# Retention V and gate weights as half-depth tiles of 512 columns, and the group norm's reciprocal root as a power on GpSimd

## The chip, the cores and the metric

The program runs on the eight cores of one Trainium2 chip. Each core takes one of the eight sequences of the batch and all the weights; the cores exchange nothing. The metric is the device time of the slowest core, in microseconds (us). TensorE's granted clock is at one of two levels, 1.2 or 2.4 GHz; the views print it as a share of 2.4 GHz.

## The reference, cut to what matters

The trunk has two layers. The first is a mixer of a gated convolution and a gated linear recurrence, the second is multi-scale retention; each is followed by a feed-forward block (FFN), and a last norm ends it. The change touches the retention layer:

```
proj = hn @ odd_w_in                       # hn: 2048 x 1024
q, k, v, g = split(proj)                   # 1024, 1024, 2048, 2048 columns; 4 heads
q, k = rotary(q, pos), rotary(k, pos) * 256 ** -0.5
# per head, in 16 chunks of 128 rows: q, k 256 wide, v, g 512 wide
o = (q k^T * D) v + (q * gamma^(i+1)) S    # D: decayed causal mask
S = gamma^128 * S + (k * gamma^(127-i))^T v
y = (o - mean(o)) * rsqrt(var(o) + 1e-6) * norm_w * silu(g)
h = h + y @ odd_w_out
```

The kernel keeps o without the row factor gamma^(i+1), which cancels in the norm apart from the epsilon. The kernel before computes rsqrt(var * gamma^(2i+2) + eps) * gamma^(i+1).

## The kernel before, in words

One list of steps (`program_steps`) is written out by hand, and each engine walks it in order and emits its own part of each step, so the list sets the order on every engine. Semaphores (`Signal`) join the engines; PSUM's eight banks are handed out by `Banks`: `take` makes TensorE wait until the bank's last user has released it.

The weights come through a ring of 12 tiles in SBUF, 512 KB each in the host's tiling, loaded by GpSimd's DMA queue at the `used` steps. An "in" tile holds all 8 depth blocks of 256 columns; a "half" tile, used so far by the first layer's V and gate alone (`hi`, `hg`), holds 4 depth blocks of 512 columns.

The retention layer goes head by head. Per head there are 8 `rotary` steps (q and k, four groups of 512 rows), and then 19 iterations over the 16 chunks, in a pipeline of four steps: `ret_flip` of chunk i-3 (four transposes of y), `ret_in` of chunk i (V into bank 0 and gate into bank 1, the transposes of k into bank 7, the scores into bank 6), the first half of `ret_out` of chunk i-3 (bank 5), `ret_mix` of chunk i-1 (output into bank 2, state update into banks 3 and 4), and the second half of `ret_out` of chunk i-3 (bank 5 again). In `ret_in`, V and gate are each made in two halves of 256 columns, 8 matmuls a half, with the 128-row block of hn as the stationary operand (`project`, L503).

In `ret_mix` VectorE takes statistics of the output (L1046, L1048), makes the variance plus epsilon (L1050), updates the state in two instructions (L1062, L1058 in the first chunk), waits for ScalarE's square root (L828), takes the reciprocal (L1065), multiplies by the row factor (L1067), and makes y1 (L1073), which releases bank 2. GpSimd makes the scaled state in bf16 (L1181) and y (L1184); in `ret_in` it multiplies the gate by the norm weight (L1175), after ScalarE's Silu (L823). VectorE's addition into h (L842) releases bank 5, and it stands behind the whole `ret_mix` in VectorE's order for the second half of `ret_out`.

During head 3, from iteration 5 on, the FFN's norm is made beside it: a square sum on ScalarE (L733), a root and a scaling on GpSimd (L1103, L1105 which is a power, L1122), eight transposes on TensorE (L509) from iteration 8 on, into banks 6 and 7 by turns, and their copy into hnT by VectorE (L862), which stands ahead of `ret_in` in VectorE's order.

Of the kernel before, what the change touches and what calls it, by code (L numbers as in the profile page):

```python
# [9 lines left out]
AF = mybir.ActivationFunctionType  # L10
# [3 lines left out]
KD = 8  # L14
# [25 lines left out]
def weight_schedule():  # L40
    L = []

    def in_tile(tag, name, pieces):
        L.append((tag, "in", name, pieces))

    def out_tile(tag, name, r0):
        L.append((tag, "out", name, r0))

    def half_tile(tag, name, k0, c0):
        L.append((tag, "half", name, (k0, c0)))  # L50

    for cp in range(2):
        for i, nm in enumerate("abc"):
            in_tile((nm, cp), ("even_w_in", 0), [(i * 512 + cp * 256, 256)])
    out_tile(("eo", 0), ("even_w_out", 0), 0)
    out_tile(("eo", 1), ("even_w_out", 0), 256)
    for hh in range(4):
        in_tile(("qf", hh), ("even_w_in", 0), [(1536 + hh * 128, 128), (2048 + hh * 128, 128)])
    for i in range(2):
        half_tile(("hi", i), ("even_w_in", 0), i * 4, 2560)  # L60
    for i in range(2):
        half_tile(("hg", i), ("even_w_in", 0), i * 4, 3072)
    out_tile(("eo", 2), ("even_w_out", 0), 512)
    out_tile(("eo", 3), ("even_w_out", 0), 768)

    def ffn(l):
        for grp in ffn_groups():
            for jp in grp:
                in_tile(("ffg", l, jp), ("ffn_w_in", l), [(jp * 256, 256)])
                in_tile(("ffu", l, jp), ("ffn_w_in", l), [(FF + jp * 256, 256)])  # L70
            for jp in grp:
                out_tile(("ffo", l, jp), ("ffn_w_out", l), jp * 256)

    ffn(0)
    for hh in range(4):
        in_tile(("rq", hh), ("odd_w_in", 0), [(hh * 256, 256)])
        in_tile(("rk", hh), ("odd_w_in", 0), [(1024 + hh * 256, 256)])
        in_tile(("rv", hh, 0), ("odd_w_in", 0), [(2048 + hh * 512, 256)])
        in_tile(("rv", hh, 1), ("odd_w_in", 0), [(2048 + hh * 512 + 256, 256)])
        in_tile(("rg", hh, 0), ("odd_w_in", 0), [(4096 + hh * 512, 256)])  # L80
        in_tile(("rg", hh, 1), ("odd_w_in", 0), [(4096 + hh * 512 + 256, 256)])
        out_tile(("ro", hh, 0), ("odd_w_out", 0), hh * 512)
        out_tile(("ro", hh, 1), ("odd_w_out", 0), hh * 512 + 256)
    ffn(1)
    return L
# [259 lines left out]
def emit(values):  # L345
# [97 lines left out]
    def sig(name):  # L443
        return Signal(nc, name, values)
# [10 lines left out]
    gsum_ok, gexp_ok, kt_ok, qt_ok, gate_ok = sig("gsum_ok"), sig("gexp_ok"), sig("kt_ok"), sig("qt_ok"), sig("gate_ok")  # L455
    head_sq, head_rs, st_ok, gwn_ok, zero_ok = sig("head_sq"), sig("head_rs"), sig("st_ok"), sig("gwn_ok"), sig("zero_ok")
    rope_dve, rope_sin = sig("rope_dve"), sig("rope_sin")
    rot_in, rot_ok, gs_ok, var_ok, sd_ok = sig("rot_in"), sig("rot_ok"), sig("gs_ok"), sig("var_ok"), sig("sd_ok")
    stb_ok, ys_ok, rs_ok, ot_ok = sig("stb_ok"), sig("ys_ok"), sig("rs_ok"), sig("ot_ok")
    bk = Banks(nc, values)  # L460
    w_done = {}
# [22 lines left out]
    def tensor_program(eng):  # L484
# [12 lines left out]
            rot["any"] += 1  # L497
            return (rot["any"] - 1) % 8

        def project(out, lhs, rhs, use=None):  # L500
            n = len(lhs)
            for i in range(n):
                mm = eng.matmul(out, lhsT=lhs[i], rhs=rhs[i], start=i == 0, stop=i == n - 1)  # L503
            if use is not None:
                bk.fill(mm, *use)

        def flip(out, src, n, use):
            for k in range(n):
# [10 lines left out]
        for s in order:  # L519
# [141 lines left out]
            elif s[0] == "ret_in":  # L661
                _, hh, t = s
                tsl = slice(t * 128, (t + 1) * 128)
                g = t // TPG
                for nm, tag, b in (("rV", "rv", 0), ("rG", "rg", 1)):
                    p = bk.take(pe, b, nm, hh, t)
                    for i in range(2):
                        pe.wait_ge(*w_at((tag, hh, i)))
                        w_done[(tag, hh, i)] = (nm, hh, t)
                        project(p[:, i * 256:(i + 1) * 256], hn_rows(t), [w_cols((tag, hh, i))[:, k, :] for k in range(KD)],  # L670
                                (nm, hh, t) if i == 1 else None)
                pt = bk.take(pe, 7, "rk_flip", hh, t)[:, 0:128].bitcast(BF16)
                pe.wait_ge(rot_ok, rot_ok.at(hh, "k", g, 1))
                for a in range(2):
                    tr = eng.transpose(out=pt[:, a * 128:(a + 1) * 128], in_=kT[:, a, tsl], identity=ident[:])
                bk.fill(tr, "rk_flip", hh, t)
                ps = bk.take(pe, 6, "r_scores", hh, t)
                project(ps[:, 0:128], [kT[:, a, tsl] for a in range(2)], [qT[:, a, tsl] for a in range(2)], ("r_scores", hh, t))
            elif s[0] == "ret_mix":
                _, hh, t = s  # L680
                tsl = slice(t * 128, (t + 1) * 128)
                po = bk.take(pe, 2, "r_o", hh, t)
                pe.wait_ge(*bk.freed("r_scores", hh, t))
                pe.wait_ge(*bk.freed("rV", hh, t))
                if t > 0:
                    pe.wait_ge(stb_ok, stb_ok.at(hh, t - 1))
                mm = eng.matmul(po[:, :], lhsT=sT2[t % 2], rhs=V_sb[t % 2], start=True, stop=t == 0)  # L687
                if t > 0:
                    for a in range(2):
                        mm = eng.matmul(po[:, :], lhsT=qT[:, a, tsl], rhs=stb[(t - 1) % 2][:, a, :], start=False, stop=a == 1)  # L690
                bk.fill(mm, "r_o", hh, t)
                if t < T - 1:
                    pe.wait_ge(*bk.freed("rk_flip", hh, t))
                    for a in range(2):
                        pkv = bk.take(pe, 3 + a, "r_kv", hh, t, a)
                        mm = eng.matmul(pkv[:, :], lhsT=ki_sb[t % 2][:, a * 128:(a + 1) * 128], rhs=V_sb[t % 2], start=True, stop=True)  # L696
                        bk.fill(mm, "r_kv", hh, t, a)
            elif s[0] == "ret_flip":
                _, hh, t = s
                pt = bk.take(pe, 6, "ry_flip", hh, t)[:, 256:512].bitcast(BF16)  # L700
                pe.wait_ge(ys_ok, ys_ok.at(hh, t))
                flip(pt, y_sb[t % 3], 4, ("ry_flip", hh, t))
            elif s[0] == "ret_out":
                _, hh, t, half = s
                p = bk.take(pe, 5, "ret_out", hh, t, half)
                pe.wait_ge(*bk.freed("ry_flip", hh, t))
                for i in range(2):
                    pe.wait_ge(*w_at(("ro", hh, i)))
                    w_done[("ro", hh, i)] = ("ret_out", hh, t, half)
                project(p[:, :], [yT[t % 2][:, j, :] for j in range(4)],  # L710
                        [w_rows(("ro", hh, j // 2))[:, j % 2, half * 512:(half + 1) * 512] for j in range(4)],
                        ("ret_out", hh, t, half))

    def scalar_program(eng):
# [11 lines left out]
        for s in order:  # L726
# [89 lines left out]
            elif s[0] == "ret_in":  # L816
# [4 lines left out]
                if (hh, t) >= (0, 2):  # L821
                    act.wait_ge(ys_ok, ys_ok.at(hh if t >= 2 else hh - 1, (t - 2) % T))
                bk.release(eng.activation(out=gsb[t % 2], in_=bk.of("rG", hh, t)[:, :], func=AF.Silu, scale=1.0), "rG", hh, t)  # L823
            elif s[0] == "ret_mix":
                _, hh, t = s
                bn = bnst[t % 2]
                act.wait_ge(var_ok, var_ok.at(hh, t))
                sd_ok.mark(eng.activation(out=bn[:, 10:11], in_=bn[:, 10:11], func=AF.Sqrt, scale=1.0), hh, t)  # L828
            elif s[0] == "ret_flip":
                _, hh, t = s  # L830
                act.wait_ge(*bk.filled("ry_flip", hh, t))
# [4 lines left out]
    def vector_program(eng):  # L836
# [20 lines left out]
        for s in order:  # L857
# [183 lines left out]
            elif s[0] == "ret_mix":  # L1041
# [5 lines left out]
                dve.wait_ge(dve_step, dve_step.n)  # L1047
                dve_step.mark(eng.bn_aggr(out=bn[:, 8:10], in_=bn[:, 0:6]))  # L1048
                dve.wait_ge(dve_step, dve_step.n)
                var_ok.mark(eng.tensor_scalar(out=bn[:, 10:11], in0=bn[:, 9:10], scalar1=rvec[:, 4 + hh:5 + hh], scalar2=EPS, op0=ALU.mult, op1=ALU.add), hh, t)  # L1050
                if t < T - 1:
                    for a in range(2):
                        dve.wait_ge(*bk.filled("r_kv", hh, t, a))
# [7 lines left out]
                            dve.wait_ge(stb_ok, stb_ok.at(hh, t - 1))  # L1061
                            up = eng.scalar_tensor_tensor(out=Ur[:, a, :], in0=Ur[:, a, :], scalar=gC, in1=pkv[:, :], op0=ALU.mult, op1=ALU.add)  # L1062
                        bk.release(up, "r_kv", hh, t, a)
                dve.wait_ge(sd_ok, sd_ok.at(hh, t))
                dve_step.mark(eng.reciprocal(out=bn[:, 11:12], in_=bn[:, 10:11]))  # L1065
                dve.wait_ge(dve_step, dve_step.n)
                dve_step.mark(eng.tensor_scalar(out=bn[:, 11:12], in0=bn[:, 11:12], scalar1=rvec[:, hh:hh + 1], scalar2=None, op0=ALU.mult))  # L1067
                dve.wait_ge(dve_step, dve_step.n)
                if t > 0:
                    dve.wait_ge(ys_ok, ys_ok.at(hh, t - 1))  # L1070
                else:
# [16 lines left out]
    def pool_program(eng):  # L1088
# [19 lines left out]
        for s in order:  # L1108
# [67 lines left out]
            elif s[0] == "ret_mix":  # L1176
                _, hh, t = s
                gC = (1.0 - 2.0 ** (-5 - hh)) ** 128
                if t < T - 1:
                    pool.wait_ge(*bk.freed("r_kv", hh, t, 1))  # L1180
                    stb_ok.mark(eng.tensor_scalar(out=stb[t % 2], in0=Ur[:, :, :], scalar1=gC, scalar2=1.0, op0=ALU.mult, op1=ALU.mult), hh, t)  # L1181
# [47 lines left out]
def make_consts():  # L1229
# [9 lines left out]
    for hh in range(4):  # L1239
        gam = 1.0 - 2.0 ** (-5 - hh)  # L1240
        kinv = gam ** (-(j + 1.0)) * (256 ** -0.5)
        rm[:, hh, :] = (j[:, None] <= j[None, :]) * kinv[:, None]
        rv[:, hh] = gam ** (j + 1.0)
        rv[:, 4 + hh] = gam ** (2 * (j + 1.0))
        rv[:, 8 + hh] = kinv
    c["c_rmask"] = rm.reshape(128, 512).astype(np.float32)
    c["c_rvec"] = rv.astype(np.float32)
# [47 lines left out]
```

## Time and profile before

| what | us |
|---|---|
| median of 3 runs | 2024.84 (2023.35 to 2025.0) |
| the profiled execution's own time | 2021.49 |
| its span, slowest core (core 4) | 2019.9 |
| spans of the eight cores | 2011.8 to 2019.9 |
| TensorE busy | 1829.8 (91%) |
| VectorE, ScalarE, GpSimd busy | 1025.0, 603.4, 602.2 |

The span runs from the first to the last instruction of the slowest core; the execution's own time has 1.6 us around it, and the median is 3.4 us above that one execution. A timeline row gives the start, the length from the first start to the last end, the engine, the line, the operation, the names and the count, and in brackets the engine's idle time ahead of it with what ended it. TensorE's rows are pipelined: a matmul's length holds its drain, so the next one starts before it ends. Some matmul records are missing.

### The profile page before, as it was taken

What the parts mean: (1) busy time and instruction counts of PE and PEld (TensorE: products, weight loads), DVE (VectorE), ACT (ScalarE), POOL (GpSimd) and SP (SyncE); (2) the same over time, 40 slices, a digit from 0 to 9 for tenths busy, and PEclk for the clock granted to TensorE, in tenths of its full rate; (3) what the DMA queues carried; (4) which work ended last, traced back from release to release, by engine and by line L of the source; (5) the groups of instructions that cost most, each with busy time, mean ns of one, the idle gap of its engine ahead of it and who ended that gap; (6) DMA issues with size and microseconds to landing.
All of it is one profiled execution on the core that took longest, in us unless ns stands there. A gap on an engine that the chain in (4) does not pass through costs nothing.

```text
span 2019.9 us, 30505 instructions; the slowest of 8 cores (2011.8 to 2019.9 us)
## 1 busy us (share of the span) xinstructions
PE 1829.8 (91%) x10025; PEld 959.2 (47%) x10216; DVE 1025.0 (51%) x1972; ACT 603.4 (30%) x1034; POOL 602.2 (30%) x756
## 2 busy tenths in 40 slices
PE   5997788799999999998989979978877999999998
PEld 2443344444444444446636636645643444444443
DVE  3764355535343342576766756756664242413328
ACT  3234455410101101215614624623652101010113
POOL 5213445610000000365545546546544000000002
PEclk9998888999999999999989989989987999999999
DMA  9305002052222222130041041031003212122004
GB/s 216 90 1 84 1 1 43 1 89 38 39 40 50 36 41 48 22 53 12 1 70 21 1 68 22 1 62 39 2 1 63 36 28 42 25 49 42 1 1 167
DMA packets 23769, 83.15 MB, mean 41 GB/s; under 512 B 2880, under 2 KB 3136, under 8 KB 23616
## 3 DMA queue, kind: packets, MB, share of 16 engines
q0 software_dynamic: 16704, 60.82, 18.2%
q1 hardware_dynamic: 6624, 20.26, 3.0%
q8 instruction: 87, 1.43, 0.3%
q14 instruction: 66, 0.54, 0.1%
q10 hardware_dynamic: 288, 0.10, 0.0%
HBM read 133.60 MB, written 8.39 MB: 70 GB/s over the span
## 4 chain that ended last, share of the span: by engine, by line
PE 80%; issue 7%; DVE 6%; DMA 3%; ACT 3%; POOL 1%; SPq 0%; DVEq 0%; ACTq 0%; POOLq 0%; another core or an unknown queue 0%
PE pm L503 75%; DMA h<-x 2%; DVE h L842 2%; PE pm L509 2%; PE pm L690 1%; PE pm L696 1%; DVE hnT L862 1%; DMA wring<-wtiles 1%; DVE arena L1046 1%; PE pm L687 1%; POOL arena L1136 1%; ACT arena L764 0%; PE pm L576 0%; ACT arena L799 0%; PE pm L575 0%
## 5 line engine op out<-in xcount | busy, mean ns | idle before, releaser
L503 PE MATMUL pm<-hnT,wring 128*128 128x512 bf16 x3886 | 870.4, 383 | 14.3 <-DVE hnT L862 10.1
L503 PEld LDWEIGHTS pm<-hnT,wring 128*128 128x128 bf16 x3968 | 390.1, 99 | 482.1 <-issue 27.9
L503 PE MATMUL pm<-wring,arena 128*128 128x512 bf16 x2076 | 507.7, 392 | 95.0 <-DVE h L842 39.4
L842 DVE TENSOR_TENSOR h<-pm,h 128x512 f32<-128x512 f32 x448 | 306.2, 689 | 195.2 <-PE pm L503 194.2
L503 PEld LDWEIGHTS pm<-wring,arena 128*128 128x128 bf16 x2176 | 206.5, 99 | 348.7 <-issue 137.0
L964 DVE TENSOR_TENSOR arena<-pm,arena 128x512 bf16<-128x512 f32 x176 | 121.8, 692 | 462.3 <-PE pm L503 459.3
L503 PE MATMUL pm<-wring,hnT 128*128 128x256 bf16 (+1 forms) x2299 | 310.8, 295 | 13.1 <-DMA wring<-wtiles 7.0
L806 ACT ACTIVATE arena<-pm 128x512 f32<-128x512 f32 x176 | 105.1, 597 | 726.6 <-PE pm L503 726.6
L1096 POOL DMA_DIRECT2D wring<-wtiles x116 | 63.2, 554 | 706.2 <-PE pm L503 674.1
L503 PEld LDWEIGHTS pm<-wring,hnT 128*128 128x128 bf16 x2304 | 227.8, 101 | 76.8 <-issue 27.8
L1175 POOL TENSOR_TENSOR arena<-arena 128x512 f32<-128x512 f32 x64 | 81.3, 1270 | 140.3 <-ACT arena L823 140.3
L733 ACT ACTIVATE junk<-h 128x1024 bf16<-128x1024 f32 x80 | 84.1, 1052 | 88.9 <-DVE h L842 57.9
L823 ACT ACT_TABLE_LOAD x59 | 75.7, 1283 | 116.7 <-POOL arena L1184 106.3
L1184 POOL TENSOR_TENSOR arena<-arena 128x512 bf16<-128x512 f32 x64 | 81.1, 1267 | 71.3 <-DVE arena L1073 71.3
L862 DVE TENSOR_TENSOR hnT<-pm,cpk 128x1024 bf16<-128x1024 bf16 x64 | 77.6, 1218 | 30.3 <-PE pm L509 30.2
L828 ACT ACT_TABLE_LOAD x60 | 77.0, 1283 | 36.9 <-DVE arena L1050 36.7
L819 ACT ACTIVATE arena<-pm 128x512 bf16<-128x512 f32 x64 | 38.0, 593 | 158.2 <-PE pm L503 158.1
L1122 POOL TENSOR_SCALAR xn<-h,nst 128x1024 bf16<-128x1024 f32 x64 | 71.5, 1118 | 23.6 <-POOL nst L1105 14.2
L1103 POOL TENSOR_SCALAR nst<-nst 128x1 f32<-128x1 f32 x80 | 16.2, 202 | 205.5 <-ACT junk L733 202.8
L1181 POOL TENSOR_SCALAR arena<-arena 128x1024 bf16<-128x1024 f32 x60 | 62.6, 1043 | 35.1 <-DVE arena L1062 29.6
L1062 DVE SCALAR_TENSOR_TENSOR arena<-arena,pm 128x512 f32<-128x512 f32 x112 | 72.0, 684 | 1.9 <-issue 0.4
L509 PE MATMUL pm<-ident,xn 128*128 128x128 bf16 x512 | 41.6, 229 | 25.8 <-POOL xn L1122 22.6
(113 smaller groups left out, 1362.1 us busy)
## 6 DMA issues: line engine op xcount, KB each, us to landing
wring<-wtiles POOLq DMA_DIRECT2D x116, 512.0 KB, 7.7
h<-x SPq DMA_DIRECT2D x16, 512.0 KB, 34.1
out<-arena SPq DMA_DIRECT2D x16, 512.0 KB, 2.7
xn<-positions SPq DMA_DIRECT2D x4, 256.0 KB, 4.4
arena<-ret_norm_w SPq DMA_DIRECT2D x4, 256.0 KB, 3.1
arena<-norm_final_w SPq DMA_DIRECT2D x1, 512.0 KB, 6.2
smask<-c_smask SPq DMA_DIRECT2D x1, 256.0 KB, 39.6
arena<-hgrn_norm_w SPq DMA_DIRECT2D x1, 256.0 KB, 27.3
```

The source lines that it names most:

```text
L503: mm = eng.matmul(out, lhsT=lhs[i], rhs=rhs[i], start=i == 0, stop=i == n - 1)
L509: tr = eng.transpose(out=out[:, k * 128:(k + 1) * 128], in_=src[:, k * 128:(k + 1) * 128], identity=ident[:])
L733: sq = eng.activation(out=junk[:], in_=h[:, t, :], func=AF.Square, scale=1.0, accum_out=nst[:, t:t + 1])
L806: si = eng.activation(out=sgt[it % 2], in_=bk.of("ffg", l, gi, c, g)[:, 0:GS], func=AF.Silu, scale=1.0)
L823: bk.release(eng.activation(out=gsb[t % 2], in_=bk.of("rG", hh, t)[:, :], func=AF.Silu, scale=1.0), "rG", hh, t)
L828: sd_ok.mark(eng.activation(out=bn[:, 10:11], in_=bn[:, 10:11], func=AF.Sqrt, scale=1.0), hh, t)
L842: bk.release(eng.tensor_tensor(out=hs, in0=bk.of(*use)[:, :], in1=hs, op=ALU.add), *use)
L862: to = eng.tensor_tensor(out=hnT[:, :, t * 128:(t + 1) * 128], in0=pt, in1=nw[p].unsqueeze(2).to_broadcast([128, KD, 128]), op=ALU.mult)
L964: up = eng.tensor_tensor(out=aT[:, c, g * GS:(g + 1) * GS], in0=bk.of(*use)[:, 0:GS], in1=sgt[i2], op=ALU.mult)
L1062: up = eng.scalar_tensor_tensor(out=Ur[:, a, :], in0=Ur[:, a, :], scalar=gC, in1=pkv[:, :], op0=ALU.mult, op1=ALU.add)
L1175: gs_ok.mark(eng.tensor_tensor(out=gsb[t % 2], in0=gsb[t % 2], in1=rnw, op=ALU.mult), hh, t)
L1184: ys_ok.mark(eng.tensor_tensor(out=y_sb[t % 3], in0=y1, in1=gsb[t % 2], op=ALU.mult), hh, t)
```

## The change

The host cuts each head's V and gate weights into half tiles, and the kernel makes V and gate by 8 matmuls of 512 columns each, where it made 16 of 256. The square root on ScalarE, and VectorE's reciprocal and row factor, go; GpSimd makes the power -0.5 in one instruction, ahead of the scaled state in its order, and VectorE's y1 waits for that.

```
-        in_tile(("rv", hh, 0), ("odd_w_in", 0), [(2048 + hh * 512, 256)])
-        in_tile(("rv", hh, 1), ("odd_w_in", 0), [(2048 + hh * 512 + 256, 256)])
-        in_tile(("rg", hh, 0), ("odd_w_in", 0), [(4096 + hh * 512, 256)])
-        in_tile(("rg", hh, 1), ("odd_w_in", 0), [(4096 + hh * 512 + 256, 256)])
+        for i in range(2):
+            half_tile(("rv", hh, i), ("odd_w_in", 0), i * 4, 2048 + hh * 512)
+        for i in range(2):
+            half_tile(("rg", hh, i), ("odd_w_in", 0), i * 4, 4096 + hh * 512)
...
# TensorE, ret_in
                     for i in range(2):
                         pe.wait_ge(*w_at((tag, hh, i)))
                         w_done[(tag, hh, i)] = (nm, hh, t)
-                        project(p[:, i * 256:(i + 1) * 256], hn_rows(t), [w_cols((tag, hh, i))[:, k, :] for k in range(KD)],
-                                (nm, hh, t) if i == 1 else None)
+                    project(p[:, :], hn_rows(t), [w_half((tag, hh, k // 4))[:, k % 4, :] for k in range(KD)], (nm, hh, t))
...
# ScalarE, ret_mix
-                act.wait_ge(var_ok, var_ok.at(hh, t))
-                sd_ok.mark(eng.activation(out=bn[:, 10:11], in_=bn[:, 10:11], func=AF.Sqrt, scale=1.0), hh, t)
...
# VectorE, ret_mix
-                var_ok.mark(eng.tensor_scalar(out=bn[:, 10:11], in0=bn[:, 9:10], scalar1=rvec[:, 4 + hh:5 + hh], scalar2=EPS, op0=ALU.mult, op1=ALU.add), hh, t)
+                var_ok.mark(eng.tensor_scalar(out=bn[:, 10:11], in0=bn[:, 9:10], scalar1=rvec[:, 4 + hh:5 + hh], scalar2=None, op0=ALU.add), hh, t)
...
-                dve.wait_ge(sd_ok, sd_ok.at(hh, t))
-                dve_step.mark(eng.reciprocal(out=bn[:, 11:12], in_=bn[:, 10:11]))
-                dve.wait_ge(dve_step, dve_step.n)
-                dve_step.mark(eng.tensor_scalar(out=bn[:, 11:12], in0=bn[:, 11:12], scalar1=rvec[:, hh:hh + 1], scalar2=None, op0=ALU.mult))
-                dve.wait_ge(dve_step, dve_step.n)
+                dve.wait_ge(rstd_ok, rstd_ok.at(hh, t))
...
# GpSimd, ret_mix, ahead of the scaled state
+                bn = bnst[t % 2]
+                pool.wait_ge(var_ok, var_ok.at(hh, t))
+                rstd_ok.mark(eng.tensor_tensor(out=bn[:, 11:12], in0=bn[:, 10:11], in1=nst[:, 62:63], op=ALU.pow), hh, t)
...
# the host's constants
-        rv[:, hh] = gam ** (j + 1.0)
-        rv[:, 4 + hh] = gam ** (2 * (j + 1.0))
+        rv[:, 4 + hh] = EPS * gam ** (-2 * (j + 1.0))
```

## Rows read from the trace of the kernel before

**Rows 1.** The page: the chain that ended last, share by engine.
```profile
PE 80%; issue 7%; DVE 6%; DMA 3%; ACT 3%; POOL 1%; SPq 0%; DVEq 0%; ACTq 0%; POOLq 0%; another core or an unknown queue 0%
```

**Rows 2.** From head 1 to 2: us, busy PE, PEld, DVE, ACT, POOL, clock, DMA.
```profile
1175.00:1233.00 58.00, 47.82 (x232) 23.41 (x236) 31.63 (x84) 6.00 (x10) 32.02 (x45) 0.85 0.45 76
```

**Rows 3.** Groups by line and form: busy us, mean ns, idle before with releasers.
```profile
L503 PE MATMUL pm<-wring,hnT 128*128 128x256 bf16 x2048 | 242.8, 278 | 5.5 <-DVE arena L1021 4.9 <-ACT arena L823 0.6
...
L828 ACT ACT_TABLE_LOAD x60 | 77.0, 1283 | 36.9 <-DVE arena L1050 36.7
L823 ACT ACT_TABLE_LOAD x59 | 75.7, 1283 | 116.7 <-POOL arena L1184 106.3 <-PE pm L503 10.3
```

**Rows 4.** Timeline of a plain step of head 1.
```profile
1103.18 0.70 DVE L1046 BATCH_NORM_STATS2 arena<-pm 128x6 f32<-128x512 f32 x1
...
1104.25 1.27 POOL L1175 TENSOR_TENSOR arena<-arena 128x512 f32<-128x512 f32 x1 [2.11 <-ACT arena L823]
1104.28 0.21 DVE L1050 TENSOR_SCALAR arena<-arena 128x1 f32<-128x1 f32 x1
...
1104.46 3.66 PE L503 MATMUL pm<-wring,hnT 128*128 128x256 bf16 x32
1104.52 1.28 DVE L1062 SCALAR_TENSOR_TENSOR arena<-arena,pm 128x512 f32<-128x512 f32 x2
...
1106.83 0.81 DVE L1073 TENSOR_SCALAR arena<-pm,arena 128x512 f32<-128x512 f32 x1 [0.18 <-DVE arena L1067]
1107.56 0.68 DVE L842 TENSOR_TENSOR h<-pm,h 128x512 f32<-128x512 f32 x1
...
1108.07 0.28 PE L503 MATMUL pm<-arena 128*128 128x128 bf16 x2
...
1108.35 0.56 PEld L503 LDWEIGHTS pm<-wring,arena 128*128 128x128 bf16 x4 [0.19 <-issue]
1108.60 0.81 PE L503 MATMUL pm<-wring,arena 128*128 128x512 bf16 x3 [0.26 <-issue]
...
1109.24 0.38 PE L687 MATMUL pm<-arena 128*128 128x512 bf16 x1
...
1110.16 0.70 DVE L1046 BATCH_NORM_STATS2 arena<-pm 128x6 f32<-128x512 f32 x1
```

**Rows 5.** Timeline of TensorE in the first layer: V and gate from half tiles.
```profile
382.63 3.63 PE L503 MATMUL pm<-wring,hnT 128*128 128x512 bf16 x16
```

**Rows 6.** The line of the norm's power: ns min/median/max, first and last start.
```profile
L1105 POOL TENSOR_TENSOR nst<-nst x80: 547/548/1065, 13.5 to 2014.6; 128x1 f32<-128x1 f32 x80
```

**Rows 7.** Timeline of TensorE in the first steps of head 1.
```profile
1080.87 0.38 PE L687 MATMUL pm<-arena 128*128 128x512 bf16 x1 [0.80 <-DVE arena L1073]
...
1094.65 0.81 PE L503 MATMUL pm<-wring,arena 128*128 128x512 bf16 x3 [1.17 <-DVE h L842]
```

**Rows 8.** Timeline of VectorE and TensorE at the end of head 1.
```profile
1178.60 1.86 PE L503 MATMUL pm<-wring,arena 128*128 128x512 bf16 x4 [3.86 <-DVE h L842]
...
1182.92 0.21 DVE L1050 TENSOR_SCALAR arena<-arena 128x1 f32<-128x1 f32 x1
...
1184.47 0.81 DVE L1073 TENSOR_SCALAR arena<-pm,arena 128x512 f32<-128x512 f32 x1 [0.18 <-DVE arena L1067]
...
1186.13 1.86 PE L503 MATMUL pm<-wring,arena 128*128 128x512 bf16 x4 [3.32 <-DVE h L842]
```

**Rows 9.** Timeline of TensorE in head 3: waits for the copy of the norm.
```profile
1440.88 0.27 PE L675 MATMUL pm<-ident,arena 128*128 128x128 bf16 x2 [1.06 <-DVE hnT L862]
...
1449.35 0.59 PE L509 MATMUL pm<-ident,arena 128*128 128x128 bf16 x4 [4.77 <-DVE hnT L862]
```

**Rows 10.** Busy time by steps of head 3, columns as in rows 2.
```profile
1434.44:1442.91 8.47, 7.34 (x62) 5.18 (x61) 6.49 (x14) 6.29 (x10) 6.73 (x8) 1.00 0.01 3
1442.91:1457.62 14.71, 9.88 (x62) 6.62 (x61) 6.49 (x14) 5.41 (x8) 5.19 (x6) 0.77 0.00 1
...
1510.67:1525.63 14.96, 10.13 (x62) 6.67 (x61) 6.50 (x14) 5.41 (x8) 5.29 (x6) 0.77 0.00 1
```

More of the change, by code:

```diff
@@ L457, in emit @@
     rope_dve, rope_sin = sig("rope_dve"), sig("rope_sin")
-    rot_in, rot_ok, gs_ok, var_ok, sd_ok = sig("rot_in"), sig("rot_ok"), sig("gs_ok"), sig("var_ok"), sig("sd_ok")
+    rot_in, rot_ok, gs_ok, var_ok, rstd_ok = sig("rot_in"), sig("rot_ok"), sig("gs_ok"), sig("var_ok"), sig("rstd_ok")
     stb_ok, ys_ok, rs_ok, ot_ok = sig("stb_ok"), sig("ys_ok"), sig("rs_ok"), sig("ot_ok")
@@ L498, in bank8, with project @@
             return (rot["any"] - 1) % 8
-        def project(out, lhs, rhs, use=None):
+        def project(out, lhs, rhs, use):
             n = len(lhs)
@@ L503, in project @@
                 mm = eng.matmul(out, lhsT=lhs[i], rhs=rhs[i], start=i == 0, stop=i == n - 1)
-            if use is not None:
-                bk.fill(mm, *use)
+            bk.fill(mm, *use)
         def flip(out, src, n, use):
@@ L823, in scalar_program @@
                 bk.release(eng.activation(out=gsb[t % 2], in_=bk.of("rG", hh, t)[:, :], func=AF.Silu, scale=1.0), "rG", hh, t)
-            elif s[0] == "ret_mix":
-                _, hh, t = s
-                bn = bnst[t % 2]
-                act.wait_ge(var_ok, var_ok.at(hh, t))
-                sd_ok.mark(eng.activation(out=bn[:, 10:11], in_=bn[:, 10:11], func=AF.Sqrt, scale=1.0), hh, t)
             elif s[0] == "ret_flip":
```

## The prediction, made before the change was run

> **What bounds the kernel now.** I read the chain first: TensorE holds 80% of it [rows 1], so an edit counts only for the TensorE time or the TensorE waits that it removes. I then looked at the retention layer with the timeline, since only its four heads change. In a plain step the chain's order is: TensorE makes V and gate in 32 matmuls, VectorE normalises the chunk before, and TensorE's next `ret_out` waits for bank 5, which VectorE's addition at 1107.56 releases [rows 4]. The reader is to see that this addition stands behind y1 (1106.83), and y1 behind the square root. The step is 1110.16 - 1103.18 = 6.98 us. The same wait, longer, stands in the first steps of a head [rows 7] and at its end [rows 8]; in head 3 the copy of the FFN's norm, queued behind the same y1, takes its place [rows 9].
>
> **The change part by part.** Times are those of the profiled execution (2021.49 us, its span 2019.9); the sum is carried over to the median of 2024.84, 3.35 above it.
>
> *The 512-wide matmuls.* The 32 matmuls of 256 take (3.66 - 0.28) x 32 / 31 = 3.49 us, 0.109 each, with 0.28 the mean length of one [rows 3, 4]. 16 of 512 from half tiles, in the first layer with the same stationary operand, take (3.63 - 0.38) x 16 / 15 = 3.47 us, 0.217 each [rows 5], with 0.38 the length of one such matmul [rows 4]. So half as many instructions save almost nothing: the narrow ones already stream, with their weight loads hidden. I take 0.03 us a step, between 0.02 and 0.05; over 64 steps 1.9 us. Waiting for both half tiles ahead of the first matmul costs nothing seen here: the DMA is no releaser of that group [rows 3]; were it one, it would be once a head. The tiles keep size, number and slot.
> The Trainium skill ("TensorE: Matmul & The Clock Gate", section "Back-to-back issue gap") has another figure: about 131 ns a matmul of 512 in a real stream. By it 16 take 2.1 us and the change saves 1.4 us a step, some 85 us in all; rows 5 are the same form in this kernel at 217 ns, so I give that no weight.
>
> *The root on GpSimd.* Removed from ScalarE: 64 square roots and some 119 table loads of 1.28 us [rows 3], which TensorE doesn't wait for directly. Removed from the way to y1: from the variance's end (1104.28 + 0.21 = 1104.49) to y1's start (1106.83) pass 2.34 us, of which the two state updates last until 1104.52 + 1.28 = 1105.80 [rows 4]. Added: a power of 0.55 us (slowest of 80: 1.07) [rows 6] on GpSimd, behind the gate's product (L1175) in its order. Even where that product stays where it is, until 1105.52, the power ends near 1106.2 (1106.7 at the slowest) and y1 starts at 1106.3. But the product waits for ScalarE's Silu, and that for its table load and for y of two chunks before [rows 3, 4]; without the loads it ends before the variance. Then the power lies beside the state updates, and y1 starts at 1105.85, 0.98 us sooner. The bounds are 0.1 and 1.0; I take 0.97. Behind the power on GpSimd the scaled state comes up to 0.2 us later and y sooner; both are wanted by TensorE a step or more on.
>
> *What TensorE gets of it, place by place.*
> Plain steps: the scores end at 1108.07 + 2 x 0.056 = 1108.18; one record of the four behind them is missing, so `ret_out` starts at 1109.24 - 4 x 0.215 = 1108.38. The wait is 0.20 us [rows 4]. With the addition 0.97 us sooner it is gone, and TensorE is late next by itself: with the 0.03 of the wider matmuls the step falls to 6.75 us, all of it TensorE's own. The wait for the first half's addition stays. There are 11 such steps in each of heads 0 to 2 and 3 in head 3: 36 x 0.2 = 7.2 us.
> First steps: in four heads each, the chunk-1 output waits 0.80 us for y1 (0.9 with the drain), the second step has a wait as in a plain one (0.2), and the third waits 1.17, of which 0.05 is the missing record less the drain [rows 7]. All are under the shift or near it, because here ScalarE is still later: 4 x (0.9 + 0.2 + 1.1) = 8.8 us.
> Ends of heads 0 to 2: two waits, 3.86 and 3.32 us, for additions behind the last two y1 [rows 8]. The first shrinks by 0.97. The second has no state update to hide the power: from 1183.13 to y1 at 1184.47 pass 1.34 us, and the power with its two waits takes about 0.8, so it shrinks by 0.5. 3 x 1.5 = 4.4 us.
> Head 3: four waits near 1.0 at the transposes of k (bank 7) and four of 4.77 at the transposes of y (bank 6) [rows 9], both for a copy on VectorE behind y1. Each shrinks by about 0.96: 8 x 0.96 = 7.7 us; its end gives 1.3 more.
>
> *The clock.* In steps with the short wait the granted clock is 1.00, in those with the long one 0.77 (full level lost after TensorE stood 4.77 us), and TensorE is busy 7.34 against 9.88 to 10.13 us [rows 10]. That is some 2.5 us of each long step beyond the wait. The long waits become 3.8 us, still far nearer to 4.77 than to the 1.06 that left the clock alone, so I count no gain. Between heads the clock is 0.85 over 58 us [rows 2]: 17 us at the lower level, worth up to 8.7. Waits of 2.9 instead of 3.9 may keep more of it, or shift a spell to a worse place; I take zero, and 8 us worse to 20 better as bounds.
>
> *Sum.* 1.9 + 7.2 + 8.8 + 4.4 + 7.7 + 1.3 = 31.3 us. 2021.5 - 31.3 = 1990.2; on the median 2024.84 - 31.3 = 1993.5 us.
>
> **The rivals.**
> (a) The clock comes back: with 3.8 us the long steps of head 3 keep the full level (4 x 2.5 = 10) and the ends of heads save half of 3 x 8.7 (13). For it: the 1.06 us wait leaves the clock alone [rows 9, 10]. Against it: 3.8 is nearly as long as the 3.86 that stands where the clock is 0.85 [rows 2, 8]. Time: 1993.5 - 23 = 1970.
> (b) Another wait takes the place of those removed. TensorE's bank 5 is one bank, and the first half's addition, which nothing here moves, releases it too; and in head 3 VectorE is busy 6.49 of 8.47 us [rows 10]. If plain steps keep their wait (7.2) and head 3 half of its own (4.5): 2005.
> (c) The change does not do what it says: the 512-wide matmuls stream as the narrow ones did and y1 is not sooner, as the power waits its turn on GpSimd. Only 1.9 us are left, or nothing: 2023.
> (d) Slower: the power comes late on GpSimd. Its place is behind the gate's product in one queue. It decides from the point where its result is later than about 1106.7 in rows 4, that is 1.2 us after the product's present end of 1105.52; every 0.1 us beyond that goes straight into TensorE's wait for bank 5. If it took two of the slowest records, 2.1 us [rows 6], y1 would start near 1107.8, 0.97 late, in some 48 steps with that wait: +47, less 1.9, gives 2070. Against it: 0.55 is the median, and GpSimd is busy no more than 6.73 of 8.47 us even in head 3 [rows 10].
>
> **How the numbers follow.** The forecast has 0.70, with its own range of 1983 to 2003 (the clock's bounds cut to what one spell more or less in each head is worth, and 0.85 to 1.0 us of shift). (a) has 0.12, (b) 0.11, (c) 0.04, (d) 0.03. A tenth of the whole below 1976 (most of (a)) and a tenth above 2007 (half of the weaker (b), and (c) and (d)) are left out. About 0.2% of the time, 4 us, is what a measurement of this kernel can tell from no change; the first three cases are faster by more: 0.93. Within it lies (c) with 0.04, slower is (d) with 0.03.
>
> **What would show it.** Plain steps of about 6.75 us between two L1046, no wait ahead of `ret_out`'s first half, y1 within 0.1 us of the second state update's end; 16 matmuls in about 3.47 us; no table loads in the heads; in head 3 waits near 0.1 and 3.8 us with clocks as now. The prediction is wrong if TensorE still waits for bank 5 in plain steps, if y1 waits for the power, or if the clock's spells in head 3 and between heads change by more than some 8 us in sum.

## The result, and the profile after

The kernel after takes 1992.64 us (median of 4 runs, 1990.67 to 1997.36) against 2024.09 (4 runs, 2022.49 to 2025.0) of the kernel before: 31.45 us less, a ratio of 0.9849 with the interval 0.983 to 0.9868. The profiled execution took 1992.33 us, its span is 1990.7 (core 6; the cores reach from 1977.6 to 1990.7). Some executions of the runs below show a lower granted clock on one die and take longer; the ratios leave them out.

The chain of the page after, share by engine, as in [rows 1]:

```profile
PE 85%; DVE 4%; issue 4%; DMA 2%; ACT 2%; POOL 2%; SPq 0%; DVEq 0%; ACTq 0%; POOLq 0%
```

TensorE's share of the chain went from 80 to 85%, VectorE's from 6 to 4. The span fell by 29.2 us while TensorE's busy time on the page rose from 1829.8 to 1837.8. The rise itself says little: the page before holds 10025 matmul records beside 10216 weight loads, so 191 are missing, while after has 9192 of each. What went is read from the waits.

The groups by line and form answer to [rows 3]; columns: busy us, mean ns, idle before with what ended it.

```profile
L503 PE MATMUL pm<-wring,hnT 128*128 128x512 bf16 x1280 | 305.1, 394 | 16.2 <-DMA wring<-wtiles 11.1 <-DVE arena L1014 5.1
...
L1062 DVE TENSOR_SCALAR arena<-pm,arena 128x512 f32<-128x512 f32 x64 | 51.6, 806 | 4.9 <-POOL arena L1170 4.8
```

The first group holds the first layer's half-tile matmuls as well; its waits for the ring (11.1) lie there, since within the retention layer the group has none (next fence). y1 (L1062) waits for the power for 4.8 us in all 64 steps together.

The waits of TensorE inside the retention layer show where the time went. These are the same groups over that layer alone, first of the kernel before (925 to 1535 us, core 4), four of them:

```profile
L503 PE MATMUL pm<-wring,arena 128*128 128x512 bf16 x440 | 128.0, 410 | 48.6 <-DVE h L842 35.2 <-issue 10.3 <-ACT arena L833 2.5
...
L509 PE MATMUL pm<-ident,arena 128*128 128x128 bf16 x248 | 25.7, 230 | 19.6 <-DVE hnT L862 19.1
L687 PE MATMUL pm<-arena 128*128 128x512 bf16 x60 | 23.5, 391 | 3.2 <-DVE arena L1073 3.2
L675 PE MATMUL pm<-ident,arena 128*128 128x128 bf16 x122 | 16.8, 219 | 4.0 <-DVE hnT L862 4.0
```

and then of the kernel after (925 to 1505 us, core 6):

```profile
L503 PE MATMUL pm<-wring,hnT 128*128 128x512 bf16 x996 | 230.1, 385 | 2.5 <-DVE arena L1014 2.5
L503 PE MATMUL pm<-wring,arena 128*128 128x512 bf16 x496 | 138.9, 406 | 26.9 <-DVE h L835 24.4 <-ACT arena L826 2.5
...
L508 PE MATMUL pm<-ident,arena 128*128 128x128 bf16 x248 | 25.1, 226 | 15.3 <-POOL arena L1176 15.0
...
L685 PE MATMUL pm<-arena 128*128 128x512 bf16 x64 | 24.9, 389 | 0.1
...
L673 PE MATMUL pm<-ident,arena 128*128 128x128 bf16 x126 | 17.3, 219 | 0.1
```

The wait ahead of the out-projection (bank 5) fell from 48.6 to 26.9, that of the transposes of y from 19.6 to 15.3; the output's wait for y1 (3.2) and the wait of the transposes of k (4.0) are gone. That is 33.0 us of waits, a rough figure: a matmul's length holds its drain, and in the first group before has 56 records fewer than after.

A plain step of head 1, answering to [rows 4]: start, length, engine, line, operation, count, idle time before.

```profile
1112.67 0.70 DVE L1039 BATCH_NORM_STATS2 arena<-pm 128x6 f32<-128x512 f32 x1
...
1113.76 0.21 DVE L1043 TENSOR_SCALAR arena<-arena 128x1 f32<-128x1 f32 x1
1113.95 3.62 PE L503 MATMUL pm<-wring,hnT 128*128 128x512 bf16 x16
1114.01 1.28 DVE L1055 SCALAR_TENSOR_TENSOR arena<-arena,pm 128x512 f32<-128x512 f32 x2
1114.12 0.55 POOL L1170 TENSOR_TENSOR arena<-arena,nst 128x1 f32<-128x1 f32 x1 [1.03 <-DVE arena L1043]
...
1115.21 0.81 DVE L1062 TENSOR_SCALAR arena<-pm,arena 128x512 f32<-128x512 f32 x1
...
1115.93 0.68 DVE L835 TENSOR_TENSOR h<-pm,h 128x512 f32<-128x512 f32 x1
...
1117.51 0.28 PE L503 MATMUL pm<-arena 128*128 128x128 bf16 x2
1117.62 1.03 PE L503 MATMUL pm<-wring,arena 128*128 128x512 bf16 x4
1118.56 1.27 POOL L1164 TENSOR_TENSOR arena<-arena 128x512 f32<-128x512 f32 x1 [0.83 <-ACT arena L821]
1119.40 0.70 DVE L1039 BATCH_NORM_STATS2 arena<-pm 128x6 f32<-128x512 f32 x1
```

The power is done at 1114.67, beside the state updates, which last until 1115.29; y1 follows them at once. The addition that releases bank 5 ends at 1116.61, and TensorE comes for the bank only at 1117.62, with no wait. y1 starts 2.54 us after the step's first statistics, where it started 3.65 us after them before [rows 4]: 1.11 us sooner. The step is 1119.40 - 1112.67 = 6.73 us, against 6.98. The gate's product (L1164) now stands at the end of the step before, as Silu no longer waits for its table.

### The profile page after: what moved, and what is told of

It reads as the page before. It is cut to its first block, busy times and chain, and to the rows that moved or that the text cites. A ratio compares the mean times of both kernels' runs of the same rounds, so it can differ in the third digit from the quotient of the medians.

```text
span 1990.7 us, 28272 instructions; the slowest of 8 cores (1977.6 to 1990.7 us)
## 1 busy us (share of the span) xinstructions
PE 1837.8 (92%) x9192; PEld 855.9 (43%) x9192; DVE 997.6 (50%) x1844; ACT 447.2 (22%) x850; POOL 635.1 (32%) x820
## 4 chain that ended last, share of the span: by engine, by line
PE 85%; DVE 4%; issue 4%; DMA 2%; ACT 2%; POOL 2%; SPq 0%; DVEq 0%; ACTq 0%; POOLq 0%
PE pm L503 79%; PE pm L508 2%; DMA h<-x 2%; DVE h L835 1%; PE pm L688 1%; PE pm L694 1%; DMA wring<-wtiles 1%; PE pm L685 1%; DVE hnT L855 1%; POOL arena L1125 1%; ACT arena L762 0%; PE pm L575 0%; DVE arena L1039 0%; PE pm L673 0%; ACT arena L797 0%
## 5 line engine op out<-in xcount | busy, mean ns | idle before, releaser
L503 PE MATMUL pm<-hnT,wring 128*128 128x512 bf16 x3968 | 879.6, 383 | 10.6 <-DVE hnT L855 10.6
L503 PE MATMUL pm<-wring,arena 128*128 128x512 bf16 x2176 | 523.7, 392 | 69.1 <-ACT arena L797 36.3
L503 PE MATMUL pm<-wring,hnT 128*128 128x512 bf16 x1280 | 305.1, 394 | 16.2 <-DMA wring<-wtiles 11.1
L503 PEld LDWEIGHTS pm<-wring,hnT 128*128 128x128 bf16 x1280 | 125.1, 101 | 163.2 <-issue 37.6
L1164 POOL TENSOR_TENSOR arena<-arena 128x512 f32<-128x512 f32 x64 | 81.1, 1267 | 69.8 <-ACT arena L821 69.8
L855 DVE TENSOR_TENSOR hnT<-pm,cpk 128x1024 bf16<-128x1024 bf16 x64 | 77.6, 1218 | 30.8 <-PE pm L508 30.6
L826 ACT ACTIVATE arena<-pm 128x512 bf16<-128x512 bf16 x64 | 38.2, 598 | 183.6 <-PE pm L508 183.6
L1029 DVE TENSOR_SCALAR arena<-pm,arena 128x256 bf16<-128x256 bf16 x64 | 22.5, 351 | 98.0 <-PE pm L673 98.0
```

What stands on the lines that cost most here:

```text
L855: to = eng.tensor_tensor(out=hnT[:, :, t * 128:(t + 1) * 128], in0=pt, in1=nw[p].unsqueeze(2).to_broadcast([128, KD, 128]), op=ALU.mult)
L1164: gs_ok.mark(eng.tensor_tensor(out=gsb[t % 2], in0=gsb[t % 2], in1=rnw, op=ALU.mult), hh, t)
```

## The experiments

The slowest core's time holds differences between cores of several us (spans of 2011.8 to 2019.9 us in one execution before), more than the steps in question, and most of that lies ahead of the retention layer. So I also give one stretch, worked out from each trace: from the retention layer's first statistics instruction to the end of the span, the median over the eight cores. It is 1098.7 us before (cores: 1098.1 to 1099.5), 1065.7 after (1064.3 to 1067.2; 33.0 less), and 1065.9 in a second profile of the kernel after.

**1. The half tiles alone.** The kernel before with the tiles and the 512-wide matmuls, and the square root as it was (`wide`).

```
-            in_tile(("rv", hh, 0), ...); in_tile(("rv", hh, 1), ...)
+            half_tile(("rv", hh, i), ("odd_w_in", 0), i * 4, 2048 + hh * 512)
```

> The 512-wide half tiles alone; the square root stays on ScalarE. My theory: the matmuls stream at either width (3.49 us for 32 of 256, 3.45 for 16 of 512), and TensorE's wait for bank 5 stays and takes a little of that back: 0.5 to 3 us faster than before, a ratio of 0.9985 to 1.000. Rival: the width carries half of the change's gain: 15 us, 0.9925. Rival by the Trainium skill (TensorE: Matmul & The Clock Gate, section Back-to-back issue gap, 131 ns a matmul of 512): 80 us, 0.96.

Measured: ratio 1.0006 (0.9996 to 1.0016); the stretch is 1098.7, the same as before. A plain step, timeline:

```profile
1111.85 0.28 PE L503 MATMUL pm<-arena 128*128 128x128 bf16 x2
1112.20 1.02 PE L503 MATMUL pm<-wring,arena 128*128 128x512 bf16 x4
```

The scores are done at 1111.96 and `ret_out` starts at 1112.20, so the wait for bank 5 is 0.24 us where it was 0.20 [rows 4]: what the wider matmuls save, TensorE waits. My figure, 0.5 to 3 us, was too high: nothing is seen, and the interval leaves at most 0.8 us. A row of 16 matmuls of 512 is 3.62 us long in the plain step of the kernel after; less the 0.38 of the last one that is 0.216 each, as in [rows 5]. The figure of the Trainium skill ("TensorE: Matmul & The Clock Gate", section "Back-to-back issue gap"), 131 ns each, from which the prediction estimated some 85 us (64 steps of 1.4 us are nearer to 90), isn't what this kernel shows.

**2. The power alone.** The kernel after with V and gate again in halves of 256 columns (`power`), the reverse of the edit above.

> The power on GpSimd alone; V and gate stay in 256-wide halves. My theory: nearly all of the gain, 26 to 33 us faster than before (0.984 to 0.987), plain steps of 6.77 us against 6.73 with the half tiles. Rival, the two parts need each other, as TensorE's shorter stream is what bank 5 must keep up with: 10 us or less (0.995).

Measured: ratio 0.984 (0.9822 to 0.9858), the stretch 1067.3 us. Two neighbouring steps' matmuls of V and gate:

```profile
1109.93 3.66 PE L503 MATMUL pm<-wring,hnT 128*128 128x256 bf16 x32
...
1116.70 1.47 PE L503 MATMUL pm<-wring,hnT 128*128 128x256 bf16 x12
```

They start 6.77 us apart. The power carries 31.4 of the 33.0 us; with the wait gone, the wider matmuls give 0.04 us a step (6.77 to 6.73). The 1.6 us by which the stretches differ fit that, but alone they would not show it, as the cores of `power` reach from 1064.7 to 1070.3. The two parts don't add: the wider matmuls are worth something only once the wait is gone.

**3. Is it the loads or the place of the root?** The kernel after, in which ScalarE makes the square root too, into a column that nobody reads, with its table loads (`idle_sqrt`). VectorE waits only for the root of two chunks before.

```
+            elif s[0] == "ret_mix":      # ScalarE
+                act.wait_ge(var_ok, var_ok.at(hh, t))
...
+                sd_ok.mark(eng.activation(out=small[:, 64:65], in_=bnst[t % 2][:, 10:11], func=AF.Sqrt, scale=1.0), hh, t)
```

> The changed kernel with ScalarE's square root put back into a cell that nobody reads, so that all the table loads return but no engine waits for their result (VectorE waits only for the root of two chunks before). My theory: the gain came from y1's way, not from the loads; plain steps stay at 6.73 us, since the gate's product, later by a load of 1.28 us, still lets the power end before the second state update; the second and third steps of a head lose up to 1 us each: 0 to 8 us above the changed kernel, 1993 to 2001 us. Rival: the loads themselves were the cost (ScalarE's load ahead of Silu holds back the gate's product and with it GpSimd's queue): 2015 us or more.

Measured: ratio 0.9854 (0.9771 to 0.9938), too wide to tell it from after by itself; the median time, 2002.81 us, is somewhat above the 1993 to 2001 expected. The stretch is 1072.9 (1068.1 to 1077.0), 7.2 us above after.

```profile
1113.13 1.27 POOL L1172 TENSOR_TENSOR arena<-arena 128x512 f32<-128x512 f32 x1 [2.11 <-ACT arena L821]
1114.14 1.28 ACT L827 ACT_TABLE_LOAD   x1 [1.15 <-DVE arena L1051]
1114.36 0.55 POOL L1178 TENSOR_TENSOR arena<-arena,nst 128x1 f32<-128x1 f32 x1
```

With the loads back the gate's product (L1172) stands right ahead of the power and ends only just before it, and still the plain steps take 6.73 us. So what TensorE got in plain steps comes from taking the root, the reciprocal and the row factor off y1's way, and not from the loads. The idle roots with their loads cost 7.2 us elsewhere, 5.0 of it in the first steps of the four heads (the second and third take 6.51 and 7.53 us, where after has 6.11 and 6.73). That is about half of what the change gained there, so in the first steps the loads did count.

**4. The power twice.** An extra power into a spare column ahead of the real one, which waits for it (`power_twice`).

```
+                pool_step.mark(eng.tensor_tensor(out=small[:, 64:65], in0=bn[:, 10:11], in1=nst[:, 62:63], op=ALU.pow))
+                pool.wait_ge(pool_step, pool_step.n)
```

> The changed kernel with the power made twice on GpSimd, the second one being the one that y1 waits for. My theory: y1 starts some 0.34 us later than behind the state update; plain steps keep 6.73 us, since the addition that releases bank 5 is 0.9 us ahead of TensorE; the ends of heads (0.34 and 0.69 each) and the waits of head 3 (0.34 each) grow: 3 to 9 us above the changed kernel, 1996 to 2002 us. Rival: the power stands on the path, so a second one of 0.69 us costs 64 x 0.69 = 44 us, 2037 us. Rival: all of it is hidden, 1993 us.

Measured: ratio 0.9841 (0.9823 to 0.9858), the stretch 1.9 us above after, less than the 3 to 9 expected.

```profile
1126.91 0.55 POOL L1170 TENSOR_TENSOR small<-arena,nst 128x1 f32<-128x1 f32 x1 [0.93 <-DVE arena L1043]
1127.60 0.55 POOL L1172 TENSOR_TENSOR arena<-arena,nst 128x1 f32<-128x1 f32 x1
1128.33 0.81 DVE L1062 TENSOR_SCALAR arena<-pm,arena 128x512 f32<-128x512 f32 x1 [0.25 <-POOL arena L1172]
```

y1 waits 0.25 us for the second power and starts 2.87 us after the statistics, 0.33 later than after, and the plain steps stay at 6.73: between the addition's end and TensorE's need lies about 1 us of slack (1116.61 to 1117.62 in the step above). The retention layer alone grew by 6.3 us, as expected; what lies behind it fell from 490.5 to 486.0, which I had not foreseen. In the 40 us behind the last statistics the granted clock is 0.91 there, against 0.74 after.

**5. The power late.** GpSimd makes the power behind the scaled state (`power_last`): the same three lines, moved below `stb_ok.mark(...)`.

> The changed kernel with GpSimd's power behind the scaled state instead of ahead of it. My theory: y1 then waits for the state updates, the scaled state (1.04 us) and the power (0.55), and starts some 1.9 us later than in the changed kernel; bank 5 has 0.9 us to spare, so plain steps become 7.7 us (36 x 1.0), first steps lose about 10, the ends 10 and the eight waits of head 3 about 15: 60 to 80 us above the changed kernel, 2053 to 2073 us, slower than before the change. Rival: the order on GpSimd does not matter, 1993 to 1997 us.

Measured: ratio 1.024 (1.0101 to 1.0379), the stretch 1151.6, 85.9 us above after.

```profile
1133.31 1.04 POOL L1170 TENSOR_SCALAR arena<-arena 128x1024 bf16<-128x1024 f32 x1 [1.73 <-DVE arena L1055]
1134.32 0.55 POOL L1173 TENSOR_TENSOR arena<-arena,nst 128x1 f32<-128x1 f32 x1
1135.04 0.81 DVE L1062 TENSOR_SCALAR arena<-pm,arena 128x512 f32<-128x512 f32 x1 [1.90 <-POOL arena L1173]
...
1136.60 1.02 PE L503 MATMUL pm<-wring,arena 128*128 128x512 bf16 x4 [0.95 <-DVE h L835]
```

y1 waits 1.90 us for the power, TensorE 0.95 for bank 5, and most plain steps take 7.85 to 7.96 us. The direction is the expected one, the size is above it (60 to 80). It shows the mechanism of rival (d), behind another instruction than (d) had in mind: the change lives by the power's place in GpSimd's queue.

**6. The long waits of head 3.** In the timeline after, one of them reads:

```profile
1426.89 1.22 DVE L855 TENSOR_TENSOR hnT<-pm,cpk 128x1024 bf16<-128x1024 bf16 x1
1426.94 1.26 POOL L1176 TENSOR_TENSOR arena<-arena 128x512 bf16<-128x512 f32 x1
...
1428.36 0.38 PE L508 MATMUL pm<-ident,arena 128*128 128x128 bf16 x4 [3.66 <-POOL arena L1176]
```

The releaser named is GpSimd's y, which ends at 1428.20; but TensorE transposes y of two chunks before, so this y is not what it needs. VectorE's copy of the norm (L855) ends at 1428.11 and releases bank 6. To tell these apart, the norm's transposes in head 3 always use bank 7 (`bank7`); GpSimd's work is untouched.

```
-                pt = bk.take(pe, bank8() if even else bank2(), "flip", p, t)
+                pt = bk.take(pe, bank8() if even else 7 if head == 3 else bank2(), "flip", p, t)
```

> The changed kernel, with head 3's transposes of the FFN's norm always into bank 7, where they went into 6 and 7 by turns. My theory: the four long steps of head 3 (12.69, 11.00, 13.01, 12.69 us) wait for VectorE's copy out of bank 6; in bank 7 they become short ones of about 7.35, and the granted clock stays at its upper level through head 3: 20 us less than the changed kernel, some 1973 us, ratio to before 0.974 to 0.977. Rival, by the releaser that the timeline names at this wait (GpSimd's y, L1176): TensorE waits for y, the bank changes nothing, 1993 us. Second rival: the wait moves to the transposes of k in full, with the clock: 1985 to 1993 us.

Measured: 1966.52 us (1965.09 to 1968.61), ratio 0.9718 (0.9701 to 0.9736); the stretch is 1039.8, 25.9 below after, where 20 was expected. Two steps of head 3 that were a short and a long one; columns as in [rows 2]:

```profile
1417.10:1424.50 7.40, 7.40 (x47) 3.70 (x46) 6.18 (x12) 2.78 (x6) 5.91 (x8) 1.00 0.01 2
1424.50:1431.70 7.20, 7.20 (x46) 3.61 (x45) 5.98 (x12) 2.79 (x6) 5.87 (x8) 1.00 0.00 1
```

TensorE is busy throughout, at the upper level, with the same work on GpSimd: the long wait was for bank 6 and VectorE's copy. Head 3's eight short and long steps give 20.1 us, the size expected; most of the rest lies behind the layer, where the cores of this one execution differ among themselves (see the part on the clock below).

The same edit on the kernel before (`before_bank7`):

> The kernel before with head 3's transposes of the FFN's norm always into bank 7. My theory: its four long steps (14.71, 13.45, 14.41, 14.96 us) become short ones of about 8.4: 24 us less, 2000 us, ratio 0.988; so that of the changed kernel's gain some 12 us in head 3 were only a part of what this wait costs. Rival: the waits of before in head 3 have another cause (the square root on ScalarE), and the bank changes nothing: ratio 1.000.

Measured: the stretch is 1071.5, 27.2 below before (ratio 0.9837, 0.9704 to 0.997); its long steps go from 13.45 to 14.96 us to 8.36. In head 3's eight steps that is 23.9 us, as expected, against 20.1 in the kernel after: sharing bank 6 cost nearly as much after the change as before it.

**7. The ends of the heads.** The last three chunks' out-projection has six halves, all in bank 5. Here they take banks 0, 1, 3, 4, 5 and 0, which V, gate and state have left by then: in `bank7` (`bank7_drain`) and in the kernel after alone (`drain`).

```
-                p = bk.take(pe, 5, "ret_out", hh, t, half)
+                p = bk.take(pe, 5 if t < T - 3 else (0, 1, 3, 4, 5, 0)[2 * (t - T + 3) + half], "ret_out", hh, t, half)
```

> The changed kernel with head 3's transposes into bank 7 as in bank7, and with the out-projection of each head's last three chunks in banks 0, 1, 3, 4, 5, 0, which are free by then, instead of bank 5 for all six halves. My theory: the waits for bank 5 at a head's end (2.75, 2.85 and two of 0.95 us) shrink to what y needs: about 4 us a head and some of the clock's loss: 12 to 28 us below bank7, 1945 to 1961 us, ratio 0.961 to 0.969. Rival: y's own chain (norm, y on GpSimd, transposes, copy) is as long, and the ends give under 4 us: 1969 to 1973 us.

> The changed kernel with only the out-projection of each head's last three chunks spread over the free banks; head 3's transposes stay in banks 6 and 7. My theory: the ends of heads give what they gave on top of bank7 (31 us from the first statistics instruction to the end of the span), since they are another wait than that of head 3: 1961 to 1968 us, with the granted clock at its upper level between heads and the four long steps of head 3 as in the changed kernel. Rival: both gains hang on one another through the clock, and alone the ends give 15 us or less: 1977 us or more.

Measured for `bank7_drain`: ratio 0.9569 (0.9467 to 0.9672), the stretch 1009.1, 30.7 below `bank7` and above what I expected. For `drain`: ratio 0.964 (0.9553 to 0.9726), the stretch 33.0 below after, where 31 was expected. The two bank edits nearly add: 56.6 us together, 25.9 and 33.0 alone. From the last statistics but one of head 1 to the first of head 2, in the kernel after (core 6) and then in `drain` (core 7), columns as in [rows 2]:

```profile
1166.51:1224.89 58.38, 50.05 (x216) 21.30 (x215) 32.78 (x87) 4.12 (x7) 32.96 (x47) 0.85 0.42 77
```

```profile
1158.96:1208.60 49.64, 44.15 (x217) 19.97 (x215) 32.50 (x85) 3.82 (x7) 33.23 (x47) 1.00 0.48 90
```

That is 8.7 us less for the same work. 5.9 of it are TensorE's busy time, with the clock at 1.00 in place of 0.85, and 2.8 its idle time (8.3 to 5.5). So the two waits at a head's end, about 3 us each, cost less by their own length, part of which stays as shorter waits, than by the 17 us at the lower level behind them. Over heads 0 to 2 the ends give 25.8 us, and 6.8 lie behind the layer.

The last comparison ran after, `drain` and `bank7_drain` side by side:

> The changed kernel once more, beside the others on one chip. Theory: 1990 to 1997 us, 26 to 34 below the kernel before. Rival: it depends on the chip, and the difference is under 20 us here.

> Both edits on top of the change, timed again for an interval, as the first timing of it scattered from 1933 to 1977 us. Theory: 1931 to 1938 us, ratio 0.954 to 0.958. Rival: the scatter belongs to the kernel, and the median is near 1953 us again, ratio 0.965.

Measured: after 1995.16 us (ratio 0.9813, 0.9726 to 0.99); `bank7_drain` 1935.74 (1932.67 to 1956.18, five of the six under 1942), ratio 0.9545 (0.9479 to 0.961), the stretch again 1009.2. It is faster than both kernels of the case, 57 to 59 us below after.

## Why the prediction was right, and which of its steps failed

The forecast was 1993.5 us; the time is 1992.64. That the two are 0.9 us apart is luck in part: most places gave more than I had summed, and the stretch behind the layer took some of it back. The steps, the kernel before on core 4 against after on core 6, from the distances between statistics instructions:

| place | predicted, us less | measured |
|---|---|---|
| first three steps of four heads | 8.8 | 9.7 |
| plain steps | 7.2 | 8.7 (36 x 0.243), and 1.0 in three that were longer than the rest |
| ends of heads 0 to 2 | 4.4 | 5.0 |
| head 3: four short and four long waits | 7.7 | 12.5 |
| end of head 3 | 1.3 | 2.6 |
| wider matmuls | 1.9 | within the rows above |
| behind the retention layer | 0 | -4.8 |
| sum | 31.3 | 34.7 (median over the cores: 33.0) |

**Plain steps** took 6.73 us where I wrote 6.75, with no wait for bank 5 and y1 in the wake of the state updates. y1 moved by 1.11 us where I took 0.97, which TensorE did not need there. The power took 542 to 564 ns in all 64, never the 1.07 that I kept as its slowest.

**First steps and ends of heads** went much as worked out. For the end of head 3 I gave 1.3 without a working; it was 2.6. At the end of head 1:

```profile
1170.73 1.87 PE L503 MATMUL pm<-wring,arena 128*128 128x512 bf16 x4 [2.75 <-DVE h L835]
...
1175.28 0.55 POOL L1170 TENSOR_TENSOR arena<-arena,nst 128x1 f32<-128x1 f32 x1 [3.69 <-DVE arena L1043]
1176.00 0.81 DVE L1062 TENSOR_SCALAR arena<-pm,arena 128x512 f32<-128x512 f32 x1 [0.87 <-POOL arena L1170]
...
1177.66 1.86 PE L503 MATMUL pm<-wring,arena 128*128 128x512 bf16 x4 [2.85 <-DVE h L835]
```

Against [rows 8], 3.86 became 2.75 and 3.32 became 2.85. The last chunk has no state update to hide the power, and there y1 waits for it (0.87), as I had costed: 3.5 of the 4.8 us of such waits lie in the four last chunks.

**The wider matmuls** were sized about right (1.9 us) behind the power, with 0.04 us a plain step where I took 0.03. Written as a term of its own it misleads: alone they give nothing (experiment 1).

**The clock** is the step that failed, though its sum came out near the zero that I took. Two steps of head 3 before, and then four of after, columns as in [rows 10]:

```profile
1465.98:1479.43 13.45, 8.62 (x62) 5.99 (x61) 6.50 (x14) 5.41 (x8) 5.30 (x6) 0.87 0.00 0
...
1487.90:1502.31 14.41, 9.59 (x62) 6.40 (x61) 6.49 (x14) 5.41 (x8) 5.18 (x6) 0.76 0.00 1
```

```profile
1423.04:1435.72 12.68, 9.02 (x47) 4.11 (x45) 6.02 (x12) 2.83 (x5) 6.93 (x9) 0.87 0.00 1
1442.97:1453.97 11.00, 7.34 (x47) 3.68 (x45) 6.03 (x12) 2.83 (x5) 7.10 (x9) 1.00 0.01 1
1461.33:1474.34 13.01, 9.00 (x47) 4.20 (x45) 6.03 (x13) 2.83 (x5) 7.02 (x9) 0.87 0.00 1
1481.58:1494.27 12.69, 9.03 (x47) 4.11 (x45) 6.03 (x12) 2.83 (x5) 7.10 (x9) 0.87 0.00 0
```

I had read 2.5 us of lost clock in each long step from two of the four; all four lose 2.54, 1.28, 2.25 and 2.79 over 7.34, 8.9 us in sum. After, three lose 1.7 and one nothing, 5.0 in sum. So 3.8 us came back where I had counted no gain and expected clocks as now. In time at the lower level the four long steps went from about 24 us to 10, which is more than the 8 us that I had named as a sign of being wrong; by its cost it is less. Between heads the 17 us stayed. The waits themselves were sized well: 4.77 became 3.66 (one 4.01) against my 3.8, and the short ones went.

Behind the retention layer about as much was lost. The hand-over to the FFN, before and after:

```profile
1534.20:1570.00 35.80, 26.02 (x147) 13.16 (x149) 15.82 (x22) 9.32 (x16) 13.77 (x22) 0.87 0.56 89
```

```profile
1500.20:1540.00 39.80, 29.64 (x146) 13.51 (x147) 15.40 (x20) 6.69 (x12) 15.63 (x25) 0.74 0.47 80
```

For as many matmuls TensorE is busy 3.6 us longer; after, the clock is at the lower level from 1504.5 to 1521.6 in one piece. From the last statistics to the end of the span pass 490.5 us, against 485.6 before. "I take zero, and 8 us worse to 20 better" named both sides, but neither place.

The change's own work doesn't settle this loss, and neither do the lengths of the steps ahead of it. In one execution of `bank7` the steps of head 3 are alike within 0.01 us on cores 1 and 4, and yet from the last statistics to the end pass 482.4 us on core 1 and 488.9 on core 4; four of the eight cores lie near the one figure and four near the other. The 40 us behind the last statistics, first of core 1 and then of core 4:

```profile
1478.84:1518.84 40.00, 32.07 (x184) 15.67 (x185) 17.13 (x23) 8.01 (x14) 15.59 (x25) 0.96 0.42 79
1475.79:1515.79 40.00, 32.07 (x155) 14.52 (x156) 16.05 (x21) 6.81 (x12) 15.60 (x25) 0.74 0.51 79
```

So one program with the same steps got the clock at 0.96 or at 0.74 there, and in the same busy time 184 matmuls or 155, some 6 us apart at the end. What decides between them no run here shows; it stays open, and that it nearly cancelled the gain in head 3 is luck.

**The rivals.** (a) came true in part and in one place, one of the four long steps of head 3; (b) did not: no other wait took the place of that for bank 5 in plain steps. (c) holds for the wide matmuls by themselves and falls for the power. (d) falls in the kernel after, and `power_last` shows that a late power costs what it feared.

## What to carry to other kernels

When a short result crosses engines, price its way to the wait that sets the step, and look at what else its new engine has queued: moving the root to one 0.55 us power in the right place took 31 us off, and that power behind one 1.04 us instruction put 86 on. Look next for buffers whose release stands behind another chain in one engine's order: changing which PSUM bank a use takes gave 26 us and 31 to 33 us here, each about as much as the whole change, and much of it through the clock behind the waits. Don't add up edits that shorten one step: a saving in TensorE's own time counts only where TensorE isn't waiting.

## What the runs showed of the hardware that I had not expected

- A wait of the same length had both outcomes: after 3.66 us TensorE's clock stayed at 1.00 in the step from 1442.97 and fell in those from 1423.04 and 1481.58.
- Between heads it fell at 1170.0, within a wait of 2.75 us (1167.98 to 1170.73), and before and after alike it is at the lower level for 17 us there, though the waits differ by 1.1 and 0.5 us.
- The same steps on two cores of one execution were followed by a clock of 0.96 and of 0.74 (`bank7`, cores 1 and 4).
- The releaser that the trace names for a wait on several semaphores (y on GpSimd, 0.09 us after the copy on VectorE) was the wrong one for 15 us of waits, as `bank7` shows.
